# The causal mask of a block's own keys: from TensorE's scores to VectorE's factors

## Chip, cores and metric

The kernel runs on all eight cores of one Trainium2 chip. Its time is the device time of the slowest core, in microseconds (us); lower is better. The engines are named as in the profile: PE (TensorE), PEld (its weight loads), DVE (VectorE), ACT (ScalarE), POOL (GpSimd), SP (SyncE, which issues DMAs).

## What is computed

One encoder layer over 2 sequences of 8192 tokens, width 1024. The part that matters here is the stick-breaking attention, 8 heads of 64:

```
z = einsum('bqhd,bkhd->bhqk', qb, kb) * scale
mask = s_idx[None, :] < t_idx[:, None]
log_fail = jnp.where(mask, jax.nn.log_sigmoid(-z), 0.0)
after = lax.cumsum(log_fail, axis=3, reverse=True) - log_fail
log_a = jax.nn.log_sigmoid(z) + after
a = jnp.where(mask, jnp.exp(log_a), 0.0)
outs.append(jnp.einsum('bhqk,bkhd->bqhd', a, vb))
```

So a key that a query may not see has the factor 1 - sigmoid(z) = 1 in the running product. Around the attention stand the input projection, a pooling mixer, the output projection, the gated MLP and a per-layer embedding; these are not touched.

## The kernel before

Each core takes one of the two sequences and every fourth block of 128 queries, 16 blocks, from the last keys to the first. Keys are stored in reverse order, so the running product goes forward in memory. The attention is cut into 144 steps, listed in `STEPS` as (s, pr, t): s from 7 down to 0 is a pair of query blocks, pr one of four pairs of heads, t the tile of 1024 keys. The steps of one (s, pr) are a sequence; there are 32, of 8 - s steps each. Its first step, t = 0, holds the block's own keys, and so the mask.

A step goes through these parts, by the names of the plan and their lines:
- `score` (PE, L1053), four quarters of 256 keys: matmuls of K and Q into one of two PSUM tiles Z. In steps with t = 0 each quarter starts with two more matmuls (L1046), one for each head: a 32-row table MKA against the table MKB, which add -30000 where the mask forbids.
- `sig` (ACT, L1293), four quarters: sigmoid(-z/8) from Z into F[k % 3], f16, slots 1 to 8.
- `loc` (DVE, L1438, L1442, L1446, L1450): the products of the eight slots of a partition, a tree. `tt` (PE, L1064) transposes the last.
- `scan` (DVE, L1461): the running product over partitions. `xt` (PE, L1070) transposes it back and `xc` (ACT, L1300) copies it to slot 0 of F.
- `e` (DVE, L1469, L1473, L1476), and in a sequence's last step `end` (DVE, L1481, on 32 partitions): the products are put behind what went before them.
- `val` (PE, L1096): the factors times the differences of values, into PSUM tile PX. `o_out` and the `o_` items after it normalise and store a finished sequence (o_y is DVE L1431).

All engines work through one list, `PLAN`, each taking its own items in order and waiting on semaphores. `make_plan` writes it: the iteration kk holds the scan of step kk, the local products of kk + 1, the sigmoids of kk + 2, and the scores 4kk + 9 to 4kk + 12, so that the scores 1 to 3 of a step k are in iteration k - 2 and score 0 at the end of k - 3. Into four gaps of each iteration the planner puts the fills, by weight and in proportion: the projections of the next s (v L903, k L915, q L930 on PE; their results are taken by ACT L1215 and DVE L1383, L1377, L1394 and L1410), for s = 0 the pooling mixer (L978 to L1003). Two PSUM tiles BG hold the fills' results. After the last step, from about 1323 us on, the token part (output projection, MLP, embedding) follows, with lines L1111 and later on PE.

The tables of constants come in at the start on POOL's queue, between the first two loads of xT; the masks are two DMAs (L757, L758) of 32 rows into MS.

Of the kernel before, what the change touches and what calls it, by code (L numbers as in the profile page):

```python
# [8 lines left out]
F16 = mybir.dt.float16  # L9
AF = mybir.ActivationFunctionType  # L10
ALU = mybir.AluOpType
# [6 lines left out]
NEG = -30000.0  # L18
# [26 lines left out]
def sequence(k):  # L45
    s, pr, t = STEPS[k]
    return 4 * (7 - s) + pr
# [166 lines left out]
def make_plan():  # L214
    plan = Plan()
    start_plan(plan)
    phases = Phases(plan)

    def step(k):
        return 0 <= k < NS  # L220

    def score(n):
        if 0 <= n < 4 * NS:
            plan.items.append(("score", n // 4, n % 4))

    for kk in range(-3, NS + 1):
        if step(kk - 1):
            plan.items.append(("val", kk - 1, 2))
            if is_last(kk - 1):
                plan.items.append(("o_out", sequence(kk - 1)))  # L230
                phases.tail += tail_items(sequence(kk - 1))
        if step(kk):
            s, pr, t = STEPS[kk]
            plan.items.append(("scan", kk))
            if not is_last(kk):
                plan.items.append(("tot", kk))
            if pr == 0 and t == 0 and s < 7:
                plan.items.append(("xfix", s))
        if step(kk + 2):
            plan.items.append(("sig", kk + 2, 0))  # L240
        score(4 * kk + 9)
        if step(kk):
            plan.items.append(("xt", kk))
        plan.flush()
        phases.gap(kk, 0)
        if step(kk):
            plan.items.append(("xc", kk))
        score(4 * kk + 10)
        if step(kk):
            plan.items.append(("val", kk, 0))  # L250
        if step(kk + 2):
            plan.items.append(("sig", kk + 2, 1))
        if step(kk + 1):
            plan.items += [("loc", kk + 1, i) for i in range(4)] + [("tt", kk + 1)]
        plan.flush()
        phases.gap(kk, 1)
        score(4 * kk + 11)
        if step(kk + 2):
            plan.items.append(("sig", kk + 2, 2))
        if step(kk):  # L260
            plan.items += [("e", kk, 0), ("e", kk, 1)]
            if is_last(kk):
                plan.items.append(("end", kk))
            plan.items.append(("val", kk, 1))
        plan.flush()
        phases.gap(kk, 2)
        score(4 * kk + 12)
        if step(kk + 2):
            plan.items.append(("sig", kk + 2, 3))
        if step(kk):  # L270
            plan.items.append(("e", kk, 2))
        plan.flush()
        phases.gap(kk, 3)
    plan.flush()
    while phases.tail:
        plan.add(phases.tail.pop(0))
    plan.flush()
    return plan.items
# [80 lines left out]
def build_program():  # L359
    nc = bass.Bass("TRN2", target_bir_lowering=False)  # L360

    def din(name, shape, dt=F32):
        return nc.dram_tensor(name, shape, dt, kind="ExternalInput").ap()
# [14 lines left out]
    g_post = din("g_post", [4, D])  # L378
    consts = din("consts", [128, 130])
    steps = din("steps", [128, 384])  # L380
    masks = din("masks", [32, 1024])
    ident32 = din("ident32", [128, 128])
    mixers = din("mixers", [2, 72, 1024])
    y_out = nc.dram_tensor("y_out", [2048, D], F32, kind="ExternalOutput").ap()
# [5 lines left out]
    with contextlib.ExitStack() as st:  # L390
# [3 lines left out]
        def sem(name):  # L394
            return st.enter_context(nc.semaphore(name))
# [30 lines left out]
        S = MS[:, 5376:5896].bitcast(F16)  # L426
        D1 = MS[:, 5896:6416].bitcast(F16)
        C1 = MS[:, 6416:6936].bitcast(F16)
        MKA = MS[:, 6936:7064]
        MKB = MS[:, 7064:7960].rearrange("p (a b t) -> p a b t", a=2, b=2)  # L430
        CSF = MS[:, 7960:8344].bitcast(F16)
        URT = MS[:, 8344:8408].bitcast(F32)
        ident16 = CSF[:, 0:128]
# [100 lines left out]
        s_fix = sem("s_fix")  # L534
        s_z = sem("s_z")
        s_f = sem("s_f")
        s_loc = sem("s_loc")
        s_tt = sem("s_tt")
        s_scan = sem("s_scan")
# [200 lines left out]
        def pool_program(e0):  # L740
# [13 lines left out]
            load_xt(0)  # L754
            e0.dma_start(out=CST[:, :], in_=consts).then_inc(d_cst, 16)
            e0.dma_start(out=CSF, in_=steps).then_inc(d_csf, 16)
            e0.dma_start(out=MKA[0:32, :], in_=masks[:, 0:128]).then_inc(d_msk, 16)  # L757
            e0.dma_start(out=MS[0:32, 7064:7960], in_=masks[:, 128:1024]).then_inc(d_msk, 16)  # L758
            load_xt(1)
            e0.memset(HALF, -0.5).then_inc(s_const, 1)  # L760
            e0.memset(D1, 0.0).then_inc(s_const, 1)
# [102 lines left out]
        def tensor_program(e0):  # L864
# [16 lines left out]
            for item in PLAN:  # L881
# [150 lines left out]
                elif kind == "score":  # L1032
# [4 lines left out]
                    if pr == 0 and t == 0 and a == 0:  # L1037
                        wait_out(e, "q", 2 * (7 - s) + 1)
                        wait_out(e, "k_mm", 4 * (7 - s) + 3, 0)
                        wait_out(e, "k_mm", 4 * (7 - s) + 3, 1)  # L1040
                    if n == 0:
                        e.wait_ge(d_msk, 32)
                    e.wait_ge(s_f, n - 1)
                    if t == 0:
                        for hh in range(2):
                            e0.matmul(z[:, hh * 512:(hh + 1) * 512].rearrange("p (j b t) -> p j b t", j=2, b=2),  # L1046
                                      lhsT=MKA[0:32, :], rhs=MKB[0:32, :, :, (3 - a) * 32:(3 - a) * 32 + 128],
                                      start=True, stop=False)
                    for par in range(2):
                        for hh in range(2):  # L1050
                            lo, hi = hh * 64, hh * 64 + 64
                            at = (s + t) * 1024 + (2 * a + par) * 128
                            inst = e0.matmul(z[:, hh * 512 + par * 256:hh * 512 + (par + 1) * 256],  # L1053
                                             lhsT=KTP[pr][lo:hi, at:at + 128], rhs=QT2[s % 2][lo:hi, pr, :],
                                             start=(t > 0), stop=(t > 0 or par == 1))
                    inst.then_inc(s_z, 1)
                elif kind == "tt":
                    k = item[1]
# [291 lines left out]
        def vector_program(e0):  # L1350
# [3 lines left out]
            for item in PLAN:  # L1354
# [72 lines left out]
                elif kind == "o_y":  # L1427
# [2 lines left out]
                    e.wait_ge(s_bg, f + 1)  # L1430
                    e0.scalar_tensor_tensor(out=YS, in0=bank[:, 0:256], scalar=GC[:, 12 + q % 4:13 + q % 4], in1=R1[q % 2],  # L1431
                                            op0=ALU.mult, op1=ALU.mult).then_inc(out_sem, 1)
                elif kind == "loc":
                    _, k, part = item
                    f = F[k % 3]
                    if part == 0:
                        e.wait_ge(s_f, 4 * k + 2)
                        e0.tensor_tensor(out=f[:, 2:5:2, :], in0=f[:, 2:5:2, :], in1=f[:, 1:4:2, :],  # L1438
                                         op=ALU.mult).then_inc(s_loc, 1)
                    elif part == 1:  # L1440
# [122 lines left out]
def _query_order():  # L1563

    i, p, two = np.meshgrid(np.arange(4), np.arange(16), np.arange(2), indexing="ij")
    return (8 * p + 2 * i + two).reshape(-1)
# [16 lines left out]

def _masks():

    a = np.zeros((32, 128), np.float32)
    b = np.zeros((32, 2, 2, 7, 16, 2), np.float32)
    p = np.arange(128)
    for blk in range(2):
        for u in range(16):  # L1590
            a[16 * blk + u] = np.where((p >= 64 * blk) & (p <= 64 * blk + u), NEG, 0.0)
            for par in range(2):
                for d in range(7):
                    for two in range(2):
                        before = d < 3 or (d == 3 and two < par)
                        q = u + 1 if before else u
                        if q < 16:
                            b[16 * blk + u, par, blk, d, q, two] = 1.0
    return np.concatenate([a, b.reshape(32, 896)], axis=1)


def _mixers(g):
# [90 lines left out]
```

## Time and profile before

| | us |
|---|---|
| median of 3 runs | 2012.1 |
| lowest, highest run | 2002.81, 2014.19 |
| profiled execution, its own time | 2009.33 |
| its span on the slowest core (core 2) | 2007.8 |
| spans of the eight cores | 1981.1 to 2007.8 |
| mean granted clock of TensorE, by core | 0.916 to 0.930 |
| PE, DVE, ACT, POOL busy | 1667.1, 1210.9, 1005.5, 283.3 |

A busy time is the union of an engine's instructions, and matmuls overlap, so the busy time of a line depends on its neighbours. Start-to-start times of the timeline tell what a matmul costs in a row of them. A granted clock of 1.00 is 2.4 GHz and 0.50 is 1.2 GHz. In the rows by stretch below stand, in this order, the stretch from and to in us and its length, then busy us (and number of instructions) of PE, PEld, DVE, ACT and POOL, then the granted clock, the busy share of the DMA engines and their GB/s. In the timeline rows stand start and duration in us, engine, line and operation, out<-in, and in brackets the idle time before it with what ended it. The attention goes from the first scan at 123.1 us to the last at 1323.0 us.

### The profile page before, as it was taken

How to read it: one execution, taken by the hardware profiler on the slowest of the kernel's cores; microseconds unless marked ns; L12 is line 12 of the kernel's file. 1: busy time of each engine (PE TensorE's matmuls, PEld its weight loads, DVE VectorE, ACT ScalarE, POOL GpSimd, SP SyncE). 2: the span in 40 equal slices, each digit the busy share in tenths (PEclk: the TensorE clock that was granted, in tenths of full speed). 3: DMA queues.
4: the chain of work that ended last, by engine and by line, in shares of the span. 5: the costliest groups of instructions: out<-in, count | busy, mean ns of one | idle time of the engine just before them, and what ended most of it. 6: DMA issues, size and time to landing. Idle time of an engine off the chain costs nothing.

```text
span 2007.8 us, 41156 instructions; the slowest of 8 cores (1981.1 to 2007.8 us)
## 1 busy us (share of the span) xinstructions
PE 1667.1 (83%) x15032; PEld 922.7 (46%) x15032; DVE 1210.9 (60%) x1673; ACT 1005.5 (50%) x1425; POOL 283.3 (14%) x520
## 2 busy tenths in 40 slices
PE   2798878878778878787888888846999999999996
PEld 1544434333334333333333333325666666666663
DVE  1356656677778887888888777732344343344343
ACT  2355545565666776666667777722233333233232
POOL 1111111121122121211111011110011000100100
PEclk9899877898889998988888998968999999999998
DMA  9652212224123322322226233334222231222211
GB/s 235 149 125 69 56 45 53 55 76 75 50 69 68 71 66 44 60 46 43 41 34 121 47 103 112 114 127 106 69 77 71 72 96 62 71 96 71 72 65 43
DMA packets 86524, 156.89 MB, mean 78 GB/s; under 512 B 20872, under 2 KB 55976, under 8 KB 84280
## 3 DMA queue, kind: packets, MB, share of 16 engines
q1 hardware_dynamic: 70056, 109.71, 16.8%
q0 software_dynamic: 16272, 44.54, 13.9%
q8 instruction: 126, 2.06, 0.4%
q14 instruction: 70, 0.57, 0.1%
HBM read 186.15 MB, written 29.39 MB: 107 GB/s over the span
## 4 chain that ended last, share of the span: by engine, by line
PE 58%; DVE 16%; issue 10%; ACT 9%; DMA 3%; POOL 1%; SPq 1%; DVEq 1%; ACTq 0%; POOLq 0%
PE BG L1129 9%; PE Z L1143 8%; PE PX L1096 7%; PE Z L1053 5%; PE BG L903 5%; PE BG L915 5%; PE Z L1046 3%; PE PX L1167 3%; ACT FT L1293 3%; PE BG L978 3%; PE PX L873 3%; DVE MS L1461 2%; DVE FT L1446 2%; DVE XT L1494 2%; DVE FT L1442 2%
## 5 line engine op out<-in xcount | busy, mean ns | idle before, releaser
L1293 ACT ACTIVATE FT<-Z 128x1024 f16<-128x1024 f32 x576 | 578.1, 1030 | 271.8 <-PE PX L1096 188.7
L1096 PE MATMUL PX<-FT,BIG 128*64 128x256 f16 x2304 | 231.7, 305 | 83.1 <-ACT FT L1300 39.1
L1053 PE MATMUL Z<-MS,BIG 64*128 64x256 bf16 x2304 | 243.0, 292 | 23.8 <-ACT FT L1293 23.6
L1129 PEld LDWEIGHTS BG<-MS,BIG 128*128 128x128 bf16 x4096 | 240.8, 98 | 31.7 <-issue 1.9
L1129 PE MATMUL BG<-MS,BIG 128*128 128x128 bf16 x4096 | 250.9, 220 | 1.7 <-DVE MS L1519 1.7
L1348 ACT ACTIVATE MS<-BG 128x512 f32<-128x512 f32 x128 | 76.4, 597 | 334.4 <-PE BG L1129 334.4
L1096 PEld LDWEIGHTS PX<-FT,BIG 128*64 128x64 f16 x2304 | 119.1, 116 | 204.2 <-issue 200.3
L903 PE MATMUL BG<-WIN,XT 128*128 128x512 bf16 x512 | 157.5, 420 | 43.8 <-DVE WIN L1360 31.2
L1476 DVE TENSOR_TENSOR FT<-FT 128x2048 f16<-128x2048 f16 x144 | 176.1, 1223 | 10.0
L1461 DVE TENSOR_TENSOR_SCAN MS<-PX,MS 128x520 f16<-128x520 f16 x144 | 177.5, 1232 | 0.0
L1531 DVE TENSOR_TENSOR FT<-MS 128x512 bf16<-128x512 f32 x64 | 44.3, 692 | 217.1 <-ACT MS L1348 217.1
L1053 PEld LDWEIGHTS Z<-MS,BIG 64*128 64x128 bf16 x2304 | 69.1, 96 | 210.0 <-issue 204.4
L915 PE MATMUL BG<-XT,WIN 128*128 128x256 bf16 x1024 | 160.9, 300 | 4.8 <-DVE BIG L1394 3.0
L783 POOL COPY MS<-MS 128x4 f16<-128x4 f16 x112 | 58.8, 525 | 660.1 <-DVE MS L1461 659.9
L1469 DVE TENSOR_TENSOR FT<-FT 128x1024 f16<-128x1024 f16 x144 | 99.0, 688 | 52.2 <-ACT FT L1300 51.4
L1143 PE MATMUL Z<-BIG,FT 128*128 128x512 bf16 x512 | 121.0, 379 | 0.0
L1143 PE MATMUL Z<-BIG,MS 128*128 128x512 bf16 x512 | 121.0, 379 | 0.0
L915 PEld LDWEIGHTS BG<-XT,WIN 128*128 128x128 bf16 x1024 | 97.5, 106 | 43.6 <-issue 27.8
L1064 PE MATMUL PX<-MS,FT 128*128 128x128 f16 x576 | 61.0, 233 | 61.9 <-DVE FT L1450 61.2
L1446 DVE TENSOR_TENSOR FT<-FT 128x1024 f16<-128x1024 f16 x144 | 99.7, 693 | 15.4 <-DVE FT L1442 0.5
L1442 DVE TENSOR_TENSOR FT<-FT 128x1024 f16<-128x1024 f16 x144 | 98.8, 686 | 2.9 <-ACT FT L1293 2.8
L1394 DVE TENSOR_TENSOR BIG<-BG,MS 128x512 bf16<-128x512 f32 x64 | 44.2, 690 | 91.4 <-PE BG L915 67.3
(131 smaller groups left out, 2114.9 us busy)
## 6 DMA issues: line engine op xcount, KB each, us to landing
BIG<-xkp SPq DMA_DIRECT2D x64, 512.0 KB, 4.6
FT<-g_post SPq DMA_DIRECT2D x48, 512.0 KB, 3.8
XT<-xtp POOLq DMA_DIRECT2D x32, 512.0 KB, 6.2
wuscr<-w_up POOLq DMA_DIRECT2D x32, 256.0 KB, 4.8
wdscr<-w_down POOLq DMA_DIRECT2D x32, 256.0 KB, 4.2
BIG<-wuscr SPq DMA_DIRECT2D x2, 4096.0 KB, 15.4
BIG<-wdscr SPq DMA_DIRECT2D x2, 4096.0 KB, 15.1
WIN<-xh SPq DMA_DIRECT2D x11, 512.0 KB, 3.8
```

The costliest lines, as they stand in the source:

```text
L903: inst = e0.matmul(bank[:, :], lhsT=xT[h % 2][:, kc, par:256:2], rhs=WINV[:, kc, 1024:1536], start=(kc == 0), stop=(kc == 7))
L915: inst = e0.matmul(bank[:, q * 256:(q + 1) * 256], lhsT=WINV[:, kc, 512 + pr * 128:512 + (pr + 1) * 128], rhs=xT[h % 2][:, kc, :], start=( ...
L1053: inst = e0.matmul(z[:, hh * 512 + par * 256:hh * 512 + (par + 1) * 256], lhsT=KTP[pr][lo:hi, at:at + 128], rhs=QT2[s % 2][lo:hi, pr, :], ...
L1096: inst = e0.matmul(OB[lo:hi, :], lhsT=FVP[pr][:, at + lo:at + hi], rhs=F[k % 3][:, slot, hh * 256:(hh + 1) * 256], start=(t == 0 and part ...
L1129: inst = e0.matmul(BG[r % 2][:, i * 128:(i + 1) * 128], lhsT=WUP[:, kc, (4 * q + i) * 128:(4 * q + i + 1) * 128], rhs=hnT[b % 2][:, kc, :] ...
L1143: inst = e0.matmul(Z[b % 2][:, hf * 512:(hf + 1) * 512], lhsT=actT[r % 2][:, i * 128:(i + 1) * 128], rhs=WDN[:, 4 * q + i, hf * 512:(hf + ...
L1293: e0.activation(out=F[k % 3][:, 1 + 2 * a:3 + 2 * a, :].rearrange("p j (h t) -> p j h t", h=2), in_=Z[n % 2][:, :].rearrange("p (h j t) -> ...
L1442: e0.tensor_tensor(out=f[:, 6:9:2, :], in0=f[:, 6:9:2, :], in1=f[:, 5:8:2, :], op=ALU.mult).then_inc(s_loc, 1)
L1446: e0.tensor_tensor(out=f[:, 4:9:4, :], in0=f[:, 4:9:4, :], in1=f[:, 2:7:4, :], op=ALU.mult).then_inc(s_loc, 1)
L1461: e0.tensor_tensor_scan(out=S, data0=TT[:, 0:520], data1=(C1 if t == 0 else D1), initial=0.0, op0=ALU.mult, op1=ALU.add).then_inc(s_scan, 1)
L1469: e0.tensor_tensor(out=f[:, 2:5:2, :], in0=f[:, 2:5:2, :], in1=f[:, 0:1, :].to_broadcast([128, 2, 512]), op=ALU.mult).then_inc(s_e, 1)
L1476: e0.tensor_tensor(out=f[:, 1:8:2, :], in0=f[:, 1:8:2, :], in1=f[:, 0:7:2, :], op=ALU.mult).then_inc(s_e, 1)
```

## The change

The mask matmuls are dropped and every score matmul starts its own sum. Instead, ahead of the local products of a step with t = 0, DVE takes twice the larger of the sigmoids and a table of 0 and 1: for query block b on the 16 partitions from 64 b, all eight slots, two heads, 128 queries. The table MK, f16, now has 128 rows (rows 0 to 15 and 64 to 79 are used) and comes in by one DMA. The first local product waits for the second of these operations (`s_mask`), and both wait for all four sigmoids.

```diff
--- before.py
+++ after.py
@@ make_plan @@
         if step(kk + 1):
+            if STEPS[kk + 1][2] == 0:
+                plan.items += [("mask", kk + 1, 0), ("mask", kk + 1, 1)]
             plan.items += [("loc", kk + 1, i) for i in range(4)] + [("tt", kk + 1)]
@@ build_program @@
-    masks = din("masks", [32, 1024])
+    masks = din("masks", [128, 1024])
...
-        MKA = MS[:, 6936:7064]
-        MKB = MS[:, 7064:7960].rearrange("p (a b t) -> p a b t", a=2, b=2)
+        MK = MS[:, 6936:7960].bitcast(F16).rearrange("p (j t) -> p j t", j=8)
@@ pool_program @@
-            e0.dma_start(out=MKA[0:32, :], in_=masks[:, 0:128]).then_inc(d_msk, 16)
-            e0.dma_start(out=MS[0:32, 7064:7960], in_=masks[:, 128:1024]).then_inc(d_msk, 16)
+            e0.dma_start(out=MK, in_=masks.rearrange("p (j t) -> p j t", j=8)).then_inc(d_msk, 16)
@@ tensor_program, score @@
-                    if n == 0:
-                        e.wait_ge(d_msk, 32)
                     e.wait_ge(s_f, n - 1)
-                    if t == 0:
-                        for hh in range(2):
-                            e0.matmul(z[:, hh * 512:(hh + 1) * 512].rearrange("p (j b t) -> p j b t", j=2, b=2),
-                                      lhsT=MKA[0:32, :], rhs=MKB[0:32, :, :, (3 - a) * 32:(3 - a) * 32 + 128],
-                                      start=True, stop=False)
...
-                                             start=(t > 0), stop=(t > 0 or par == 1))
+                                             start=True, stop=True)
@@ vector_program @@
+                elif kind == "mask":
+                    _, k, b = item
+                    e.wait_ge(s_f, 4 * k + 4)
+                    if k == 0:
+                        e.wait_ge(d_msk, 16)
+                    own = F[k % 3][64 * b:64 * b + 16, 1:9, :].rearrange("p j (h b t) -> p j h b t", h=2, b=2)[:, :, :, b, :]
+                    e0.tensor_tensor(out=own, in0=own,
+                                     in1=MK[64 * b:64 * b + 16].unsqueeze(2).to_broadcast([16, 8, 2, 128]),
+                                     op=ALU.max).then_inc(s_mask, 1)
                 elif kind == "loc":
                     _, k, part = item
                     f = F[k % 3]
                     if part == 0:
                         e.wait_ge(s_f, 4 * k + 2)
+                        if STEPS[k][2] == 0:
+                            e.wait_ge(s_mask, 2 * sequence(k) + 2)
```

Where the instructions stand, DVE: from the scan of step 90 (s = 1, pr = 0, t = 6) to that of step 91, the first of a sequence. Before (L1438 to L1450 are the local products, L1469 to L1476 with L1481 the corrections):

```order
L1461 SCALAR_TENSOR_TENSOR MS<-PX,MS 128x520
L1438 TENSOR_TENSOR FT<-FT 128x2x512
L1442 TENSOR_TENSOR FT<-FT 128x2x512
L1446 TENSOR_TENSOR FT<-FT 128x2x512
L1450 TENSOR_TENSOR FT<-FT 128x512
L1469 TENSOR_TENSOR FT<-FT 128x2x512
L1473 TENSOR_TENSOR FT<-FT 128x512
L1481 TENSOR_TENSOR FT<-FT 32x512
L1476 TENSOR_TENSOR FT<-FT 128x4x512
L1461 SCALAR_TENSOR_TENSOR MS<-PX,MS 128x520
```

and in the changed kernel:

```order
L1466 SCALAR_TENSOR_TENSOR MS<-PX,MS 128x520
L1433 TENSOR_TENSOR FT<-FT,MS 16x16x128 x2
L1443 TENSOR_TENSOR FT<-FT 128x2x512
L1447 TENSOR_TENSOR FT<-FT 128x2x512
L1451 TENSOR_TENSOR FT<-FT 128x2x512
L1455 TENSOR_TENSOR FT<-FT 128x512
L1474 TENSOR_TENSOR FT<-FT 128x2x512
L1478 TENSOR_TENSOR FT<-FT 128x512
L1486 TENSOR_TENSOR FT<-FT 32x512
L1481 TENSOR_TENSOR FT<-FT 128x4x512
L1466 SCALAR_TENSOR_TENSOR MS<-PX,MS 128x520
```

The two maxima (L1433) stand between the scan and the first local product; nothing else has moved.

PE, one iteration earlier, from the transposes of the scan of step 89 (L1070) on, before:

```order
L1070 MATMUL PX<-MS 128x128 x4
L903 MATMUL BG<-WIN,XT 128x512 x2
L1046 MATMUL Z<-MS 128x512 x2
L1053 MATMUL Z<-MS,BIG 128x256 x4
L1096 MATMUL PX<-FT,BIG 64x256 x2
L1064 MATMUL PX<-MS,FT 128x128 x4
L1046 MATMUL Z<-MS 128x512 x2
L1053 MATMUL Z<-MS,BIG 128x256 x4
L1096 MATMUL PX<-FT,BIG 64x256 x6
```

and in the changed kernel:

```order
L1064 MATMUL PX<-MS 128x128 x4
L904 MATMUL BG<-WIN,XT 128x512 x2
L1047 MATMUL Z<-MS,BIG 128x256 x4
L1090 MATMUL PX<-FT,BIG 64x256 x2
L1058 MATMUL PX<-MS,FT 128x128 x4
L1047 MATMUL Z<-MS,BIG 128x256 x4
L1090 MATMUL PX<-FT,BIG 64x256 x6
```

The pairs of mask matmuls (L1046) ahead of the scores of step 91 are gone; the fills (L903, then L904) and the values stay in their places.

## Rows read from the trace of the kernel before

**Rows 1.** Busy time of each engine by stretch of the span, slowest core.
```profile
0.00:95.00 95.00, 49.36 (x322) 31.27 (x323) 22.58 (x40) 25.68 (x39) 13.65 (x33) 0.91 0.79 195
95.00:176.00 81.00, 74.57 (x597) 40.05 (x594) 45.32 (x73) 40.46 (x63) 15.34 (x22) 0.94 0.43 101
176.00:547.00 371.00, 306.90 (x2459) 147.73 (x2457) 252.04 (x377) 206.48 (x298) 59.99 (x97) 0.85 0.27 61
547.00:1323.00 776.00, 630.94 (x5671) 297.76 (x5667) 632.63 (x908) 536.40 (x717) 131.97 (x220) 0.91 0.31 68
```

**Rows 2.** Waits of PE: who for whom, us in total, times, longest.
```profile
PE PX L1064 <- DVE FT L1450: 61.2, 56, 2.6
```

**Rows 3.** The chain that ended last, shares of the span by line.
```profile
PE BG L1129 9%; PE Z L1143 8%; PE PX L1096 7%; PE Z L1053 5%; PE BG L903 5%; PE BG L915 5%; PE Z L1046 3%; PE PX L1167 3%; ACT FT L1293 3%; PE BG L978 3%; PE PX L873 3%; DVE MS L1461 2%; DVE FT L1446 2%; DVE XT L1494 2%; DVE FT L1442 2%
```

**Rows 4.** Timeline of PE in a mask iteration (k = 91).
```profile
922.13 0.60 PE L1046 MATMUL Z<-MS 32*128 32x512 bf16 x2
922.66 0.39 PE L1053 MATMUL Z<-MS,BIG 64*128 64x256 bf16 x4
```

**Rows 5.** Timeline of DVE in the product iteration behind it.
```profile
927.75 1.23 DVE L1461 TENSOR_TENSOR_SCAN MS<-PX,MS 128x520 f16<-128x520 f16 x1
928.90 0.67 DVE L1438 TENSOR_TENSOR FT<-FT 128x1024 f16<-128x1024 f16 x1
929.48 0.69 DVE L1442 TENSOR_TENSOR FT<-FT 128x1024 f16<-128x1024 f16 x1
930.27 0.69 DVE L1446 TENSOR_TENSOR FT<-FT 128x1024 f16<-128x1024 f16 x1
...
932.20 0.43 DVE L1473 TENSOR_TENSOR FT<-FT 128x512 f16<-128x512 f16 x1
932.66 0.42 DVE L1481 TENSOR_TENSOR FT<-FT 32x512 f16<-32x512 f16 x1
933.11 1.23 DVE L1476 TENSOR_TENSOR FT<-FT 128x2048 f16<-128x2048 f16 x1
934.25 1.23 DVE L1461 TENSOR_TENSOR_SCAN MS<-PX,MS 128x520 f16<-128x520 f16 x1
```

**Rows 6.** Mask matmuls, line L1046, by stretch: us, PE busy, PEld busy, clock.
```profile
95.00:176.00 81.00, 13.15 (x42) 2.32 (x42) 0.94 0.43 101
176.00:547.00 371.00, 35.78 (x96) 5.39 (x94) 0.85 0.27 61
547.00:1323.00 776.00, 35.93 (x120) 6.61 (x120) 0.91 0.31 68
```

**Rows 7.** Mask iterations of s = 6 to 4, columns as in rows 1.
```profile
322.10:335.40 13.30, 13.30 (x78) 6.49 (x74) 7.95 (x14) 5.21 (x6) 1.58 (x3) 0.56 0.16 46
...
380.00:394.20 14.20, 14.16 (x66) 4.75 (x65) 6.43 (x11) 6.76 (x9) 3.27 (x5) 0.50 0.12 39
...
487.20:498.50 11.30, 11.30 (x48) 3.12 (x46) 5.79 (x9) 4.65 (x6) 1.88 (x4) 0.50 0.74 119
sum 150.00, PE 138.72 PEld 63.14 DVE 87.14 ACT 68.82 POOL 31.56; mean PE 11.56 PEld 5.26 DVE 7.26 ACT 5.74 POOL 2.63
```

**Rows 8.** Mask iterations of s = 3 to 0.
```profile
921.60:927.70 6.10, 5.49 (x50) 2.08 (x50) 5.68 (x9) 4.29 (x5) 1.24 (x3) 1.00 0.71 129
...
sum 112.50, PE 108.77 PEld 41.31 DVE 94.29 ACT 80.91 POOL 25.10; mean PE 6.80 PEld 2.58 DVE 5.89 ACT 5.06 POOL 1.57
```

**Rows 9.** Product iterations of s = 6 to 4.
```profile
498.50:513.50 15.00, 11.94 (x81) 4.72 (x81) 7.58 (x13) 5.97 (x7) 0.00 (x0) 0.73 0.00 1
sum 113.90, PE 89.17 PEld 46.98 DVE 88.85 ACT 67.45 POOL 4.79; mean PE 7.43 PEld 3.92 DVE 7.40 ACT 5.62 POOL 0.40
```

**Rows 10.** Timeline of DVE in the longest of them.
```profile
506.44 0.69 DVE L1383 TENSOR_TENSOR BIG<-BIG 128x1024 f16<-128x1024 f16 x1 [6.66 <-ACT BIG L1215]
```

**Rows 11.** Product iterations of s = 3 to 0.
```profile
540.00:546.50 6.50, 4.33 (x44) 2.20 (x42) 6.12 (x11) 5.66 (x8) 0.00 (x0) 0.93 0.03 6
...
sum 122.10, PE 98.85 PEld 46.04 DVE 102.95 ACT 99.50 POOL 2.57; mean PE 6.18 PEld 2.88 DVE 6.43 ACT 6.22 POOL 0.16
```

More of the change, by code:

```diff
@@ L536, in build_program @@
         s_f = sem("s_f")
+        s_mask = sem("s_mask")
         s_loc = sem("s_loc")
@@ L1584, in _masks @@
 def _masks():
[L1586 to L1599, printed above, removed]
+    out = np.zeros((128, 8, 128), np.float32)
+    x = _query_order()
+    for p in range(16):
+        for j in range(8):
+            out[p, j] = out[64 + p, j] = 8 * p + j <= x
+    return out.reshape(128, 1024)
 def _mixers(g):
```

## Prediction

> **What bounds the kernel now.** I read the stages first, then the removed matmuls, then one sequence boundary instruction by instruction, then sums over all boundaries. The stages [rows 1] show three regimes before the token part, which the change does not touch: 95 to 176 us (s = 7), where PE is busy 74.57 of 81 us and DVE 45.32; 176 to 547 us (s = 6 to 4), PE 306.90 of 371 and DVE 252.04; 547 to 1323 us (s = 3 to 0), where the two are level, PE 630.94 and DVE 632.63 of 776. So one microsecond of PE is worth most early, one of DVE late. The reader should not subtract shares: both engines work in order and wait for one another at each step, PE for the last local product alone 61.2 us in 56 waits [rows 2]. Of the chain of waits that ended last 3% lies on the mask matmuls [rows 3], some 60 us of 2007.8.
>
> The change acts in two neighbouring iterations, which I name by the first step k of a sequence (t = 0). In the **mask iteration** (scan of k-2 to scan of k-1) stand three of k's four pairs of mask matmuls; the fourth is just ahead of it. In the **product iteration** (scan of k-1 to scan of k) DVE forms k's local products; there the two new operations go. For k = 91 both are on view. On PE [rows 4] a pair takes 0.53 us start to start (922.13 to 922.66). On DVE [rows 5] scan, products and corrections follow one another with almost nothing between.
>
> **What is removed.** 256 matmuls of 32 rows by 512 columns: 13.15, 35.78 and 35.93 us busy in the three stretches [rows 6]; of the first one's 42 matmuls 32 belong to s = 7, so 10.0 us. Their weight loads run beside other work and cost nothing.
> - s = 7: PE is busy 92% of the stretch [rows 1]; I take 9 of the 10.0 us. Ends 5 and 10.
> - s = 6 to 4, mask iterations: 150.00 us for 12, PE busy 138.72, DVE 87.14 [rows 7]. Three quarters of 35.78 is 26.8; DVE with 0.42 us of idle each (what a bare iteration keeps: 6.10 us with 5.68 busy [rows 8]) needs only 92.2, so it is no floor. I take 24, ends 13 and 27. The quarter before it, 9.0: I take 5.
> - s = 3 to 0, mask iterations: PE busy 108.77 of 112.50 us, so PE sets their length, but DVE has 94.29 [rows 8], and with 16 times 0.42 the floor is 101.0. Of 26.9 us of matmuls at most 11.5 come back; I take 9, ends 4 and 11.5. The quarter before: 2.
>
> **What is added.** 64 maxima, 16 x 2048 elements of f16. DVE's time goes by elements of a partition, not by partitions: 32x512 takes 0.42 us where 128x512 takes 0.43 [rows 5]. The nearest row for 2048 elements, the 128x2048 product, takes 1.23 us [rows 5], with the same types and inner rows of 512 where these have 128. Lower bound 1.15 us (start to start of product and scan, 933.11 to 934.25); upper bound, if it ran at one element a cycle, twice 1.23. I take 1.23, as all operands are f16 and unit stride inside, as in L1438 to L1476.
> Start to start: DVE lets an independent neighbour on the same partitions begin early (0.58 us after a 0.67 us one, L1438 to L1442), but around the product on partitions 96 to 127 there is no such overlap: L1473 to L1481 0.46 for 0.43, L1481 to L1476 0.45 for 0.42 [rows 5]. The second maximum starts on partition 64, so I take 1.27 for it after the first. The first local product now waits for the second maximum, and a dependent pair costs 0.79 for 0.69 (L1442 to L1446): 1.33. Together 2.60 us a sequence.
> The Trainium skill, VectorE: DVE Perf Modes, section Two Vector instructions with no wait between them, says that an instruction whose operands start in another group of 32 partitions than the last ones is held until all before it are finished. By that rule the pair costs what I take; without it, it would be 2.48, 4 us less over 32 sequences; the trace agrees at L1481.
>
> The wait for all four sigmoids where the first product waited for two costs nothing: DVE starts the scan at 927.75 and L1438 at 928.90 with no wait for ACT between [rows 5]; were that cover gone, the maximum would be late by what is missing of one sigmoid. Queued behind the maxima on DVE are the products, the corrections (L1469 to L1476) and the next scan; PE waits for them with the transposes L1064 and the values L1096.
> - s = 7: 4 x 2.60 = 10.4 us. DVE is idle 35.7 of 81 us there; I take 3, ends 0 and 10.4.
> - s = 6 to 4, product iterations: 113.90 us, DVE 88.85 [rows 9]. With 12 x 0.42 of idle and 31.2 us added DVE needs 125.1: at least 11.2 more, at most 31.2. The idle time helps only where it lies behind the maxima. In the longest, 498.5 to 513.5, 6.66 of its 7.4 us are one wait for ACT, which waits for PE, ahead of the products [rows 10]. I take 22.
> - s = 3 to 0: 122.10 us, DVE 102.95 [rows 11], with 6.7 of idle and 41.6 added 151.3: at least 29.2, at most 41.6. At 540.0 to 546.5 DVE has 0.38 us of idle, nothing to give [rows 11]. I take 30.
> - The iteration after: PE and ACT come into it further ahead, which shortens waits of DVE for fill results: -4, ends -12 and 0.
> - The table of masks grows from 128 to 512 KB on POOL's queue, ahead of the second load of xT: 384 KB at 195 GB/s [rows 1] is 2.0 us if nothing hides it, and one DMA issue goes. I take +1, ends 0 and 2.
>
> **Sum** against the profiled execution (2009.3 us): removed 9 + 24 + 5 + 9 + 2 = 49; added 3 + 22 + 30 - 4 + 1 = 52. Net +3, so 2012. The profiled execution is 2.8 us under the median of the runs (2012.1) and within their spread of 2002.8 to 2014.2, so 2012 stands for no change. About 0.5% (10 us) is what a measurement of this kernel can tell from none.
>
> **Rivals.**
> 1. *Slower: the product iterations absorb nothing.* For it: PE waits at L1064 for the last product 61.2 us [rows 2], so where DVE gives that product 2.60 us later the whole step goes later, and the idle time of DVE is waits that only move along. Against: twelve early product iterations hold 20 us of idle above the floor. Its price: added 3 + 31.2 + 41.6 + 1 = 76.8 less 49, +28: 2037. It decides once DVE's idle in the product iterations stays as it is now (25 and 19 us) while they lengthen by 2.6 each.
> 2. *Faster: the clock.* Of the early mask iterations three run at a granted clock of 0.56, 0.50 and 0.50, with PE busy all the time [rows 7], that is mostly at 1.2 GHz. Low-level time by the clock column, 2 x (1 - clock) x length, is 11.7, 14.2 and 11.3 us for these. Should the level stay at 2.4 GHz once the 32-row ones are gone, half of these 37 us, 19, comes back, and with PE far ahead the early loss is nearer its lower end, 11 for 22: 3 - 19 - 11 = -27, 1985. Against: the level also falls where PE waits (0.73 in 498.5 to 513.5 [rows 9]), and the change makes PE wait more; that same effect could also take some us away.
> 3. *The maximum does not run at two elements a cycle.* 64 x 1.1 us more on DVE, at the late share at least: over +65, 2078. Nothing in the rows speaks for it but the inner rows of 128.
> That the change does not do what it says can be excluded by the order: the L1046 rows are gone and the maxima stand ahead of the products.
>
> **Chances.** Balance as summed, 2000 to 2025: 0.45, of which 0.34 within 0.5%, 0.05 faster and 0.06 slower. Slower rival (2025 to 2055): 0.28, of which 0.02 within. Faster rival (1975 to 2002): 0.24, 0.02 within. Slow maximum: 0.03. This gives faster 0.27, same 0.38, slower 0.35. The range of the balance alone is 2000 to 2025; to leave out no more than 2 in 10 I take 1982 to 2046.
>
> **What would show it.** Durations of the maxima near 1.23 us, the second 1.27 after the first, the product 1.33 after that. Late mask iterations near 103 us for 16 (from 112.5), late product iterations near 152 (from 122.1); early 126 (from 150) and 136 (from 113.9). The stretch to 176 us shorter by some 5 us, 176 to 547 by 7, 547 to 1323 longer by about 15; the token part the same. The forecast is wrong if the late stretch does not lengthen (then DVE was not its bound), if the early one does not shorten (then PE's matmuls were hidden in its waits for DVE), or if the low-level time before 547 us changes by tens of microseconds.

## The result and the profile after

The changed kernel takes 2095.2 us (median of 4 runs, 2063.2 to 2159.9) where the kernel before takes 2013.1 (4 runs, 2002.8 to 2017.0). In two of its four runs the cores of one die ran at a lower clock, as in some runs of most kernels here, the one before among them; the two undisturbed ones took 2063.2 and 2068.6 us, and against undisturbed runs of the kernel before the ratio is 1.027, 95% interval 1.020 to 1.034. So the change costs about 54 us, give or take 14, and its time lies outside the range of 1982 to 2046 that was taken. The profiled execution has a span of 2067.1 us on its slowest core, core 5.

Busy time by stretch, columns as in [rows 1]. First core 5 of the kernel before, so that the same core is compared; the stretches end at the first scan, the first scan of s = 6, the first of s = 3, the last scan, and the end.

```profile
0.00:122.70 122.70, 76.18 (x546) 46.66 (x547) 33.42 (x59) 40.41 (x58) 16.66 (x39) 0.96 0.74 182
122.70:173.90 51.20, 44.81 (x373) 22.90 (x371) 34.31 (x56) 25.60 (x45) 12.19 (x16) 0.93 0.36 75
173.90:542.50 368.60, 302.78 (x2455) 147.18 (x2453) 251.59 (x378) 206.23 (x298) 59.31 (x97) 0.85 0.27 62
542.50:1315.30 772.80, 628.27 (x5673) 296.77 (x5671) 632.75 (x907) 536.55 (x718) 132.50 (x220) 0.92 0.31 68
1315.30:2005.00 689.70, 606.34 (x5992) 406.82 (x5992) 258.19 (x279) 196.45 (x309) 62.38 (x149) 0.95 0.26 80
```

Then the changed kernel:

```profile
0.00:124.80 124.80, 76.40 (x527) 47.82 (x528) 35.80 (x60) 40.37 (x58) 16.49 (x38) 0.90 0.72 181
124.80:183.10 58.30, 42.75 (x346) 23.21 (x344) 43.71 (x63) 25.11 (x44) 12.87 (x16) 0.84 0.34 75
183.10:565.30 382.20, 275.24 (x2364) 142.47 (x2363) 280.85 (x402) 205.17 (x298) 60.49 (x97) 0.85 0.28 60
565.30:1373.00 807.70, 623.63 (x5554) 299.42 (x5552) 668.68 (x939) 535.95 (x717) 130.79 (x220) 0.87 0.31 65
1373.00:2067.00 694.00, 606.88 (x5992) 406.44 (x5992) 258.23 (x279) 196.56 (x309) 62.38 (x149) 0.95 0.25 79
```

Every stretch of the attention is longer, by 7.1, 13.6 and 34.9 us, also the two early ones in which PE was the busier engine and has become much less busy (302.78 to 275.24 us in s = 6 to 4). DVE's busy time grows by 9.4, 29.3 and 35.9 us. In s = 3 to 0 the stretch grows by about as much as DVE's work. And there the granted clock falls from 0.92 to 0.87 (0.88 on the other seven cores in this stretch of the changed kernel), though PE has less to do. The token part, in which nothing changed, differs by 4.3 us on this core.

The waits of PE, who for whom, us in total, times, longest, changed kernel; the row answers to [rows 2]:

```profile
PE PX L1058 <- DVE FT L1455: 143.0, 81, 5.5
```

PE's wait for the last local product has grown from 61.2 to 143.0 us, by 81.8. That this is also what 32 sequences of 2.54 us of added DVE work make is chance: with neither mask (below) the wait is already 78.0 us, as PE comes earlier, so 17 of the 81.8 us come with the removal and 65 with the maxima.

The timeline of DVE in the product iteration of k = 91, to be held against [rows 5]:

```profile
966.68 1.23 DVE L1466 TENSOR_TENSOR_SCAN MS<-PX,MS 128x520 f16<-128x520 f16 x1
967.83 2.44 DVE L1433 TENSOR_TENSOR FT<-FT,MS 16x2048 f16<-16x2048 f16 x2
970.37 0.69 DVE L1443 TENSOR_TENSOR FT<-FT 128x1024 f16<-128x1024 f16 x1
...
974.15 0.42 DVE L1486 TENSOR_TENSOR FT<-FT 32x512 f16<-32x512 f16 x1
974.60 1.22 DVE L1481 TENSOR_TENSOR FT<-FT 128x2048 f16<-128x2048 f16 x1
975.74 1.23 DVE L1466 TENSOR_TENSOR_SCAN MS<-PX,MS 128x520 f16<-128x520 f16 x1
```

and of PE in the same iteration:

```profile
968.55 0.59 PE L904 MATMUL BG<-WIN,XT 128*128 128x512 bf16 x2
...
969.82 0.30 PE L1090 MATMUL PX<-FT,BIG 128*64 128x256 f16 x2
973.13 0.40 PE L1058 MATMUL PX<-MS,FT 128*128 128x128 f16 x4 [3.01 <-DVE FT L1455]
973.46 0.61 PE L1047 MATMUL Z<-MS,BIG 64*128 64x256 bf16 x4
...
975.26 1.03 PE L904 MATMUL BG<-WIN,XT 128*128 128x512 bf16 x2
```

The two maxima take 2.54 us, from the start of the first to the start of the product behind them (967.83 to 970.37); the iteration goes from 6.50 us (927.75 to 934.25) to 9.06, that is by 2.56. PE meanwhile stands idle 3.01 us ahead of its transposes, and within some 2 us of its return it runs at 1.2 GHz: the same two fill matmuls take 1.03 us instead of 0.59. That is a second price, beside the first.

Sums over the iterations, against [rows 7 to 11], which are of core 2: mask iterations of s = 6 to 4, then of s = 3 to 0, product iterations of s = 6 to 4, then of s = 3 to 0, changed kernel, core 5.

```profile
sum 136.70, PE 108.27 PEld 57.59 DVE 89.91 ACT 69.37 POOL 31.67; mean PE 9.02 PEld 4.80 DVE 7.49 ACT 5.78 POOL 2.64
sum 106.20, PE 86.69 PEld 38.04 DVE 93.42 ACT 85.15 POOL 24.79; mean PE 5.42 PEld 2.38 DVE 5.84 ACT 5.32 POOL 1.55
sum 142.60, PE 90.34 PEld 47.21 DVE 117.45 ACT 64.70 POOL 5.34; mean PE 7.53 PEld 3.93 DVE 9.79 ACT 5.39 POOL 0.44
sum 156.80, PE 101.79 PEld 47.22 DVE 141.14 ACT 90.45 POOL 2.57; mean PE 6.36 PEld 2.95 DVE 8.82 ACT 5.65 POOL 0.16
```

Mask iterations are 13.3 and 6.3 us shorter, product iterations 28.7 and 34.7 longer. DVE's idle time in the product iterations is 25.2 and 15.7 us, where it was 25.1 and 19.2: it absorbed next to nothing.

### The profile page after: what moved, and what is told of

Same layout as the page of the kernel before. It is cut to its first block, busy times and chain, and to the rows that moved or that the text cites. A ratio compares the mean times of both kernels' runs of the same rounds, so it can differ in the third digit from the quotient of the medians.

```text
span 2067.1 us, 40707 instructions; the slowest of 8 cores (2046.5 to 2067.1 us)
## 1 busy us (share of the span) xinstructions
PE 1624.9 (79%) x14776; PEld 919.4 (44%) x14776; DVE 1287.3 (62%) x1737; ACT 1003.2 (49%) x1425; POOL 283.0 (14%) x519
## 4 chain that ended last, share of the span: by engine, by line
PE 51%; DVE 23%; issue 11%; ACT 9%; DMA 3%; POOL 1%; DVEq 1%; SPq 1%; ACTq 0%; POOLq 0%
PE BG L1123 9%; PE Z L1137 8%; PE PX L1090 6%; PE BG L916 5%; PE BG L904 4%; PE Z L1047 4%; DVE FT L1433 4%; DVE MS L1466 3%; PE PX L1161 3%; PE PX L874 3%; DVE FT L1451 3%; ACT FT L1287 3%; DVE FT L1443 3%; DVE FT L1447 2%; PE BG L979 2%
## 5 line engine op out<-in xcount | busy, mean ns | idle before, releaser
L1090 PE MATMUL PX<-FT,BIG 128*64 128x256 f16 x2304 | 237.4, 311 | 87.3 <-ACT FT L1294 46.7
L1047 PE MATMUL Z<-MS,BIG 64*128 64x256 bf16 x2304 | 248.6, 297 | 29.7 <-ACT FT L1287 28.7
L904 PE MATMUL BG<-WIN,XT 128*128 128x512 bf16 x512 | 168.3, 444 | 45.0 <-DVE WIN L1354 31.5
L1481 DVE TENSOR_TENSOR FT<-FT 128x2048 f16<-128x2048 f16 x144 | 176.1, 1223 | 10.7 <-DVE FT L1478 0.9
L1058 PE MATMUL PX<-MS,FT 128*128 128x128 f16 x576 | 63.4, 240 | 143.3 <-DVE FT L1455 143.0
L916 PE MATMUL BG<-XT,WIN 128*128 128x256 bf16 x1024 | 167.0, 308 | 5.3 <-DVE BIG L1388 3.0
L1058 PEld LDWEIGHTS PX<-MS,FT 128*128 128x128 f16 x576 | 37.6, 104 | 165.1 <-issue 158.5
```

The source lines that it names most:

```text
L904: inst = e0.matmul(bank[:, :], lhsT=xT[h % 2][:, kc, par:256:2], rhs=WINV[:, kc, 1024:1536], start=(kc == 0), stop=(kc == 7))
L916: inst = e0.matmul(bank[:, q * 256:(q + 1) * 256], lhsT=WINV[:, kc, 512 + pr * 128:512 + (pr + 1) * 128], rhs=xT[h % 2][:, kc, :], start=( ...
L1058: inst = e0.transpose(TTR[:, r, 2:130], F[k % 3][:, 8, r * 128:(r + 1) * 128], ident16)
L1090: inst = e0.matmul(OB[lo:hi, :], lhsT=FVP[pr][:, at + lo:at + hi], rhs=F[k % 3][:, slot, hh * 256:(hh + 1) * 256], start=(t == 0 and part ...
L1481: e0.tensor_tensor(out=f[:, 1:8:2, :], in0=f[:, 1:8:2, :], in1=f[:, 0:7:2, :], op=ALU.mult).then_inc(s_e, 1)
```

## The experiments

Ratios are to the kernel before, run beside it on the same chip, with a 95% interval; microseconds are worked out from the ratio at 2013 us. The change's own ratio is known to 0.007 either way, so whatever is a difference to it carries some 14 us of doubt.

**Both masks.** The addition alone. To the kernel before come the two maxima with their waits, as in the change, and their table MK on partitions 0 to 15 and 64 to 79; the tables of the mask matmuls go to partitions 32 to 63 to make room:

```diff
-            e0.dma_start(out=MKA[0:32, :], in_=masks[:, 0:128]).then_inc(d_msk, 16)
-            e0.dma_start(out=MS[0:32, 7064:7960], in_=masks[:, 128:1024]).then_inc(d_msk, 16)
+            e0.dma_start(out=MKA[32:64, :], in_=masks[:, 0:128]).then_inc(d_msk, 16)
+            e0.dma_start(out=MS[32:64, 7064:7960], in_=masks[:, 128:1024]).then_inc(d_msk, 16)
+            for b in range(2):
+                e0.dma_start(out=MK[64 * b:64 * b + 16], in_=maxes[64 * b:64 * b + 16, :].rearrange("p (j t) -> p j t", j=8)).then_inc(d_max, 16)
...
-                                      lhsT=MKA[0:32, :], rhs=MKB[0:32, :, :, (3 - a) * 32:(3 - a) * 32 + 128],
+                                      lhsT=MKA[32:64, :], rhs=MKB[32:64, :, :, (3 - a) * 32:(3 - a) * 32 + 128],
```

> Both masks at once: the mask matmuls stay (their tables now on partitions 32 to 63), and the two maxima are added. This is the addition alone. Before 2013, the change 2067 to 2095. Theory 1 (the added 83 us of DVE lie on the path, since PE waits at the transposes of the last product, 61 us before and 143 us with the change, and the removal gives back some 20 us): 2080 to 2095, PE waits for the last product some 130 us. Rival, the removal gives nothing: the time of the change itself, about 2067. Rival, the clock (the loss comes from PE having less to do and falling to 1.2 GHz more often): with the matmuls back the low-level time of s = 3 to 0 falls from some 218 us towards the 160 of before and the time to 2040 or less.

Measured 1.0467 (1.0447 to 1.0488), +94 us, above the 2080 to 2095 us that I expected. It is 13 us more than the 81 that 32 times 2.54 make. The low-level time of s = 3 to 0 did not fall; the clock column of that stretch is 0.86 against 0.87 in the change:

```profile
588.90:1417.20 828.30, 663.04 (x5646) 306.82 (x5672) 670.14 (x938) 537.78 (x717) 129.78 (x220) 0.86 0.33 63
```

So the lower clock comes with the added maxima, not with the removed matmuls.

**Neither mask.** The removal alone: the change without its two maxima and without the product's wait for them, so this kernel leaves the causal mask of the own block out. To the change:

```diff
-            if STEPS[kk + 1][2] == 0:
-                plan.items += [("mask", kk + 1, 0), ("mask", kk + 1, 1)]
...
-                        if STEPS[k][2] == 0:
-                            e.wait_ge(s_mask, 2 * sequence(k) + 2)
```

> Neither mask: no mask matmuls and no maxima (the causal mask of the own block is left out of the computation). This is the removal alone. Theory 1: 15 to 30 us under the kernel before, 1985 to 1998, most of it in s = 6 to 4. Rival, the mask matmuls were hidden in PE's waits: 2005 to 2013. Rival, PE is the bound all through: the 60 us of the chain come back, about 1955.

Measured 0.9762 (0.9741 to 0.9783), -48 us, where I expected 15 to 30. Stretches s = 7, 6 to 4 and 3 to 0:

```profile
122.10:170.90 48.80, 38.84 (x353) 21.88 (x352) 34.23 (x55) 25.55 (x45) 12.06 (x15) 0.93 0.37 87
170.90:516.80 345.90, 264.34 (x2359) 138.47 (x2359) 251.70 (x378) 204.72 (x298) 60.43 (x97) 0.89 0.29 65
516.80:1273.90 757.10, 593.83 (x5554) 289.22 (x5552) 632.01 (x908) 535.18 (x718) 132.92 (x220) 0.92 0.32 70
```

So the removal was worth having; 23 us of it lie in s = 6 to 4 and 16 in s = 3 to 0, against core 5 of the kernel before. The same sums over iterations as above, in the same order, for this kernel:

```profile
sum 131.40, PE 104.15 PEld 56.21 DVE 87.18 ACT 68.26 POOL 31.36; mean PE 8.68 PEld 4.68 DVE 7.26 ACT 5.69 POOL 2.61
sum 106.10, PE 87.45 PEld 38.34 DVE 93.52 ACT 86.02 POOL 24.82; mean PE 5.47 PEld 2.40 DVE 5.85 ACT 5.38 POOL 1.55
sum 107.90, PE 81.91 PEld 44.48 DVE 88.72 ACT 65.45 POOL 4.84; mean PE 6.83 PEld 3.71 DVE 7.39 ACT 5.45 POOL 0.40
sum 118.10, PE 92.16 PEld 43.62 DVE 102.32 ACT 92.53 POOL 2.57; mean PE 5.76 PEld 2.73 DVE 6.40 ACT 5.78 POOL 0.16
```

They part the two effects. The removal alone shortens the mask iterations by 18.6 and 6.4 us and the product iterations, which hold hardly any mask matmul, by 6.0 and 4.0. The maxima then lengthen the product iterations by 34.7 and 38.7 us (142.6 and 156.8 in the change), that is 2.9 us in each of the 12 and 2.4 in each of the 16, 73.4 in all where 28 times 2.54 make 71.1: the whole of the added work, with nothing absorbed. Outside them the maxima cost 5.3 us in the early mask iterations, and in the remaining iterations of s = 3 to 0 another 11.8.

Against this kernel, the change's two maxima cost 1.027 - 0.976 = 0.051, 102 us, 21 more than their own time, give or take 15. Within that doubt the two parts add: 94 us for the maxima on top of the kernel before, less 48 for the removal, is 46 where the change costs 54 with an interval of 40 to 68.

**The same work behind the products.** The maxima take each sigmoid with itself, behind the local products, and the corrections wait for them in the products' place. This kernel too leaves the mask out. To the change:

```diff
+            plan.items += [("loc", kk + 1, i) for i in range(4)] + [("tt", kk + 1)]
             if STEPS[kk + 1][2] == 0:
                 plan.items += [("mask", kk + 1, 0), ("mask", kk + 1, 1)]
-            plan.items += [("loc", kk + 1, i) for i in range(4)] + [("tt", kk + 1)]
...
+                    e.wait_ge(s_loc, 4 * k + 4)
+                    own = F[k % 3][64 * b:64 * b + 16, 1:5, :]
+                    e0.tensor_tensor(out=own, in0=own, in1=own,
                                      op=ALU.max).then_inc(s_mask, 1)
...
+                        if STEPS[k][2] == 0:
+                            e.wait_ge(s_mask, 2 * sequence(k) + 2)
```

> No mask matmuls; two DVE operations of the same kind and size (16 x 2048 f16, each a maximum of slots 1 to 4 with themselves) stand behind the four local products, so that PE's transposes of the last product do not wait for them (the mask is left out of the computation). Theory 1 in its form 'the wait of PE for the last product is the price': clearly under the change, 2010 to 2035. Rival 'DVE has no slack in the product iteration wherever the work stands': like the change, 2060 to 2075.

Measured 1.0175 (1.0156 to 1.0193), +35 us: 83 us over the kernel with neither. The operations have the same kind and size, 1.22 us each:

```profile
L1431 DVE TENSOR_TENSOR FT<-FT 16x2048 f16<-16x2048 f16 x64 | 77.8, 1215 | 4.7 <-DVE FT L1450 0.5
```

The result lies between the two times that I expected, 2010 to 2035 and 2060 to 2075. Most of the price is paid wherever the work stands in the iteration: PE's wait only moves from the transposes to the values that need the corrections, as the waits of PE show, first in this kernel, then in the one with neither mask.

```profile
PE PX L1090 <- DVE FT L1475: 87.0, 57, 3.1
PE PX L1058 <- DVE FT L1450: 79.5, 73, 2.7
...
PE PX L1056 <- DVE FT L1451: 78.0, 73, 2.6
PE PX L1088 <- DVE FT L1474: 29.7, 38, 2.2
```

In the product iteration of k = 91 the two operations put 2.68 us between the last local product and the first correction here (3.02 us start to start where the kernel before has 0.34), and 32 times 2.68 is 86. So behind the products the work costs its full start-to-start time and no more. Ahead of the transposes it costs 19 us more than that run (1.027 - 1.0175), with 14 us of doubt.

**Unread matmuls where PE waits.** To the change, ahead of the transposes:

```diff
+                    if STEPS[k][2] == 0:
+                        for i in range(16):
+                            e0.matmul(PX[:, 264:512], lhsT=ident, rhs=WIN[:, 0:248], start=True, stop=True)
                     e.wait_ge(s_loc, 4 * k + 4)
```

> The change with 16 matmuls of 248 columns that nobody reads ahead of the transposes of the last product in the 32 steps with t = 0, some 1.7 us each where PE would wait 2.6 us longer than before. Clock theory: low-level time of s = 3 to 0 falls from 218 us by 40 or more and the time by 10 to 20 us, to 2050. Theory 1: the clock is no cause, time within 5 us of the change, or up to 15 us more where PE was late already.

Measured 1.0118 (1.0102 to 1.0134), +24 us: 512 matmuls more, and 31 us less than the change, where I expected 10 to 20. The clock column goes from 0.85 to 0.93 and from 0.87 to 0.92 in the stretches of s = 6 to 4 and 3 to 0:

```profile
180.10:550.00 369.90, 279.21 (x2561) 154.26 (x2558) 280.69 (x402) 205.37 (x298) 60.69 (x97) 0.93 0.27 62
550.00:1344.80 794.80, 625.67 (x5791) 313.68 (x5787) 668.42 (x939) 535.77 (x717) 131.85 (x220) 0.92 0.32 66
```

**One maximum.** Half the dose: the change with the maximum for block 0 only, so the mask of block 1 is left out:

```diff
-                plan.items += [("mask", kk + 1, 0), ("mask", kk + 1, 1)]
+                plan.items += [("mask", kk + 1, 0)]
...
-                            e.wait_ge(s_mask, 2 * sequence(k) + 2)
+                            e.wait_ge(s_mask, sequence(k) + 1)
```

> The change with the maximum for query block 0 alone (the mask of block 1's own keys is left out of the computation): half the dose, 41 us less on DVE than the change. With neither mask 0.976 of before, with both maxima 1.027. Theory 1 (each added microsecond of DVE lies on the path, whatever PE does): half way between, 1.001, about 2015. Rival (a wait of PE that must pass a length before the clock falls, so that the second maximum costs more than the first): clearly under the middle, 0.99 or less.

Measured 0.9973 (0.9954 to 0.9993), -5 us. The middle between neither and both is 1.0016. The first maximum costs 0.021, 42 us, the second 0.030, 60 us. 32 times 1.22 us would be 39. So the first costs about its own time and the second perhaps half as much again: the measured value is 0.004 under the middle, which is just the doubt of the middle, and well over the 0.99 or less that the rival expected. The clock column of s = 3 to 0 is 0.92 with none, 0.90 with one and 0.87 with two (over all eight cores, 0.91 to 0.92, 0.90 to 0.91 and 0.87 to 0.88).

**Mask matmuls side by side.** To the kernel before:

```diff
-            e0.dma_start(out=MKA[0:32, :], in_=masks[:, 0:128]).then_inc(d_msk, 16)
-            e0.dma_start(out=MS[0:32, 7064:7960], in_=masks[:, 128:1024]).then_inc(d_msk, 16)
+            for at in (0, 64):
+                e0.dma_start(out=MS[at:at + 32, 6936:7960], in_=masks).then_inc(d_msk, 16)
...
-                                      lhsT=MKA[0:32, :], rhs=MKB[0:32, :, :, (3 - a) * 32:(3 - a) * 32 + 128],
+                                      lhsT=MKA[64 * hh:64 * hh + 32, :],
+                                      rhs=MKB[64 * hh:64 * hh + 32, :, :, (3 - a) * 32:(3 - a) * 32 + 128],
```

> The kernel before with the mask table also on partitions 64 to 95, and the second head's mask matmul reading it there, so that the two of a pair stand on different rows of the array and can run side by side as the score matmuls of two heads do (four of them take 0.39 us). If they do: a pair costs some 0.3 instead of 0.53 us start to start, and of the 48 us that the removal of all mask matmuls gives some 20 come back: about 1992. If they do not: 2013.

Its profiled execution took 1979.2 us; more runs of the same kernel put an interval on it.

> The same kernel as the pair of row groups, to put an interval on it: the profiled execution took 1979 us where before took 2006 to 2013. Expected ratio 0.983, 0.978 to 0.988.

Measured 0.9855 (0.9831 to 0.9879), -29 us, with the whole mask in place. The timeline of PE shows how: a pair and what follows it are 0.32 us apart (889.65 to 889.97), 0.53 in [rows 4].

```profile
889.65 0.39 PE L1046 MATMUL Z<-MS 32*128 32x512 bf16 x2
889.97 0.39 PE L1054 MATMUL Z<-MS,BIG 64*128 64x256 bf16 x4
```

**Unread matmuls in the kernel before.** Four of 248 columns ahead of the transposes in all 144 steps, 576 in all:

```diff
+                    for i in range(4):
+                        e0.matmul(PX[:, 264:512], lhsT=ident16, rhs=CSF[:, 0:248], start=True, stop=True)
```

> The kernel before with 4 matmuls of 248 columns that nobody reads (0.4 us) ahead of the transposes of the last product in all 144 steps. If the clock costs the kernel before as well: low-level time from 176 us on falls from 276 us by 60 or more and the time by 10 us or more. Rival (they delay PE by 58 us where it is late, and PE is the bound early): 2015 to 2040.

Measured 0.9913 (0.987 to 0.9956), -18 us. Clock columns 0.92 and 0.95 (from 0.85 and 0.92):

```profile
173.60:533.40 359.80, 301.94 (x2613) 153.72 (x2609) 251.87 (x378) 207.00 (x298) 62.03 (x98) 0.92 0.27 63
533.40:1310.00 776.60, 651.61 (x6081) 325.04 (x6079) 633.55 (x909) 538.71 (x718) 131.24 (x220) 0.95 0.31 68
```

**Both fills compared.** To the change, the same with 16 in steps with t = 0:

```diff
+                    for i in range(16 if STEPS[k][2] == 0 else 4):
+                        e0.matmul(PX[:, 264:512], lhsT=ident16, rhs=CSF[:, 0:248], start=True, stop=True)
```

> The change with unread matmuls ahead of the transposes in all steps, 16 where t = 0 and 4 elsewhere; to be compared with the kernel before with 4 in all steps (0.991). With 16 in the 32 steps alone it was 1.012. Theory 'two parts' (DVE time on the path, and the clock on top): low-level time from 176 us on under 160, time 1.005 to 1.010, so that the change costs still 15 to 20 us over the filled kernel before, the part that is not the clock's; rival (the clock was all of the loss): 0.991.

Measured 1.0088 (1.0054 to 1.0121), +18 us. Against the kernel before with its fill the change still costs 0.0175, 35 us, where I expected 15 to 20 and where it costs 54 without fills. So at a clock column of 0.95 and 0.96 on the one side and 0.92 and 0.95 on the other some 35 us are left, which is about the maxima's own time less the removal (81 - 48 = 33). I put the other 19 down to the clock. That is argued and not shown: the two costs carry 11 and 14 us of doubt, and the fills also take PE time.

**Half of the mask on POOL.** To the change, block 0's maximum is taken from DVE and put behind each sigmoid on POOL, as a sum cut off at 1; the local products wait for it (`s_pm`):

```diff
+                elif kind == "pmask":
+                    _, k, a = item
+                    e.wait_ge(s_f, 4 * k + a + 1)
+                    own = F[k % 3][0:16, 1 + 2 * a:3 + 2 * a, :].rearrange("p j (h b t) -> p j h b t", h=2, b=2)[:, :, :, 0, :]
+                    e0.tensor_tensor(out=own, in0=own,
+                                     in1=MK[0:16, 2 * a:2 * a + 2].unsqueeze(2).to_broadcast([16, 2, 2, 128]),
+                                     op=ALU.add).then_inc(s_pm, 1)
+                    e.wait_ge(s_pm, 8 * sequence(k) + 2 * a + 1)
+                    e0.tensor_scalar(out=own, in0=own, scalar1=1.0, scalar2=None, op0=ALU.min).then_inc(s_pm, 1)
```

> The change with block 0's mask on POOL, by quarters right behind each sigmoid (add the table, then take the smaller of that and 1: 8 operations on 16x512 for a sequence), and block 1's maximum on DVE as in the change. If a POOL operation takes 0.8 us or less, all but the last are hidden and the time is that of one maximum, about 2015. If it takes over 1 us, DVE waits for POOL ahead of the first products and the time is 2060 or more.

Measured 1.087 (1.070 to 1.104). The pair of POOL operations takes 1.33 + 1.65 us for 512 elements of 16 partitions, 11.9 us a sequence, and DVE waits for it (first row):

```profile
DVE FT L1470 <- POOL FT L800: 71.7, 20, 6.2
...
L800 POOL TENSOR_SCALAR FT<-FT 16x512 f16<-16x512 f16 x128 | 211.6, 1653 | 21.1 <-POOL FT L796 19.6 <-ACT FT L1307 1.2 <-PE BG L1012 0.2
L796 POOL TENSOR_TENSOR FT<-FT,MS 16x512 f16<-16x512 f16 x128 | 170.2, 1330 | 48.6 <-ACT FT L1307 48.1
```

The wait is not all of it. DVE's own operations are slower in this kernel: its maximum takes 1435 ns in the mean where the kernel with one maximum has 1193, the last local product 517 where it has 425. In all DVE is busy 1324.6 us for 1249.3.

**Pair and fill together.** The tables on two groups of partitions and the four unread matmuls, to the kernel before.

> The pair on two row groups and the 4 unread matmuls in all 144 steps. Each alone gives 0.983 and 0.991. If they work on different things (issue time of PE, and clock level), 0.975 to 0.980. If both live on the same low-level time (the pair alone already took the low-level time of s = 6 to 4 from 105 to 60 us), 0.983 to 0.990.

Measured 0.9839 (0.9810 to 0.9867), not to be told from the pair alone (0.9855), though the mean granted clock rose from 0.93 to 0.95 of full speed. So a higher clock is not by itself less time, and what unread matmuls give the two other kernels cannot be read off the clock column. The pair with the mask on PE, without fill, is the version to keep: it beats the kernel before by 29 us and the change by some 80.

## Why the prediction was wrong

- *The price of the maxima* was right: 1.22 us for the second after the first (I took 1.27), 1.32 for the product after that (1.33), 2.54 a sequence against 2.60. The second maximum starts when the first ends, and no sooner (1.22 us after it, at a mean of 1.21 each). By the Trainium skill, VectorE: DVE Perf Modes, section Two Vector instructions with no wait between them, an instruction that starts on another group of 32 partitions than the last one is held until all before it have finished; the trace agrees. The number of partitions makes little difference: 16x2048 takes 1.21 us, 128x2048 1.22.
- *The step that failed* is the share of the added work that DVE's idle time was to absorb ("The idle time helps only where it lies behind the maxima"): 22 taken of 31.2 us early ("I take 22"), 30 of 41.6 late, 3 of 10.4 in s = 7. Nothing was absorbed. Against the kernel with neither mask the product iterations grew by 34.7 and 38.7 us and the stretch of s = 7 by 9.5 (48.8 to 58.3): 82.9 us, where the full price by my own 2.60 is 83.2 and I had charged 55. DVE's idle time there is 25 and 16 us, and 19 and 16 with neither mask. Against the kernel before the two groups grew by only 28.7 and 34.7 us, since the removal shortens these iterations too, and by that difference alone the step would look nearly right. This is rival 1. Its price of +28 was half of the 54 measured: it had the maxima of s = 6 to 0 whole, but the mask iterations gave 19.6 us where it took 33, s = 7 became 7.1 us longer where it had 6 shorter, and it had nothing for the other iterations of s = 3 to 0. DVE's idle microseconds were waits for PE and ACT, which in turn wait for DVE's product within the same iteration, so they moved along with it. The experiment with the work behind the products shows that the order within the iteration changes little of this: 83 us.
- *The removal* was right in sum, and that was luck. I took 49 us; alone it gives 48. But I had 33 us of it in the mask iterations and 9 in s = 7, and alone it gives 18.6 and 6.4 us in the mask iterations and 2.4 in s = 7 (51.2 to 48.8); another 10.0 come in the product iterations, where I had none. In the changed kernel the mask iterations gave 13.3 and 6.3.
- *The clock* I had as a rival on the faster side. It worked on the other: with the added waits of PE comes more time at 1.2 GHz. With the waits partly filled by unread matmuls 31 of the 54 us are gone. The sentence that the same effect "could also take some us away" carried no number in the sum, and by the fill comparison it needed some 19, as far as that comparison goes. (The rival's 1985 goes by the median of 2012; from 2009.3, as in the sum, its -27 gives 1982.)
- *The carry of -4* into the next iteration did not come in s = 3 to 0: outside mask and product iterations that stretch is 11.8 us longer with the maxima than with neither. Early it is 3.7 us shorter. No run tests the carry alone.
- *The larger table* (+1 taken): the first scan is 2.1 us later on core 5; over all cores it lies between 118.8 and 124.8 us in the changed kernel and between 119.3 and 124.1 in the kernel before, and no run parts this from their spread.

By these pieces: the maxima cost 94 us on top of the kernel before and 102 where neither mask stands. 81 of it are DVE's own time, start to start, and that part is shown. The rest, 13 and 21 us, is clear of the doubt. It is about what the place ahead of the transposes costs (19) and what the fills return (19), both of which barely are; whether these are one and the same thing is not settled, since work behind the products also raises PE's waits and keeps the clock at 0.87 in s = 3 to 0 without costing more than its own time.

## What to carry to other kernels

Where engines work in order through one loop, with products of each needed by the other within the iteration, the idle time of an engine is no room for more work: price an addition on the serial chain at its full start-to-start time, and ask of each idle stretch whether its end moves when the addition comes. A wait of TensorE that grows can cost more than its own length, as the clock may fall with it; here the maxima cost 94 to 102 us for 81 us of their own. And before moving small-row matmuls to another engine, see whether they can stand side by side on other rows of the array: here that gave 29 us for one changed matmul line and a second copy of the table.

## What was not expected of the hardware

- Matmuls that nobody reads make this kernel faster: 576 of them, 18 us less before; 512 of them, 31 us less in the change.
- A pair of 32-row matmuls with their tables on partitions 0 to 31 and 64 to 95 takes 0.32 us to the next instruction, on the same partitions 0.53.
- PE can be busy all of a stretch and at 1.2 GHz all of it: 14.16 of 14.20 us at a clock of 0.50 [rows 7].
- POOL's addition of 16x512 f16 elements takes 1.33 us, more than DVE's maximum of 16x2048 (1.21), and with POOL at work on the same tiles DVE's maximum takes 1.44 us instead of 1.19.
